# Decayed scores of a linear attention: products cut to blocks, a masked copy of blocks, and signed half differences of the decays

## What was changed

Levels 0 to 4 and the diagonal lie within blocks of 32 tokens. For these TensorE now multiplies only the 32x32 blocks on the diagonal (16 products for 512 tokens), all six into one bank a unit, and the masked copy goes into a compact tile `inner`, 128 columns a head, from which ScalarE spreads four row blocks into `attn`. Levels 5 and 6 are multiplied for their quarter or half of the chunk alone and ScalarE copies them without a mask. The diagonal moves to second place in a head's order. The differences are made in two halves, each with the sign the exponential needs, so the absolute value is gone; they are made two units ahead instead of one, in a ring of 6 instead of 3. The wait for the finished `attn` moves behind the first transposes. Passing `inner` through the callers is left out of the diff.

```diff
--- before.py
+++ after.py
@@ -3550,20 +3550,23 @@
-    SIGNALS = ("hgrn_cleared", "subtracted", "unsigned", "decays_raised", "decayed_pairs", "paired",
-               "placed")
-    RING = 3
-    BANKS = (2, 3, 4, 5)
-    def __init__(self, m, first, last, attention, pairs, q, k, b, attn, e, x):
+    SIGNALS = ("hgrn_cleared", "subtracted", "decays_raised", "decayed_pairs", "paired",
+               "placed", "placed_wide", "spread_out")
+    RING, RING_E = 3, 6
+    WITHIN = (0, LEVELS, 1, 2, 3, 4)
+    WITHIN_BANKS, WIDE_BANKS = (2, 3), {5: 4, 6: 5}
+    def __init__(self, m, first, last, attention, pairs, q, k, b, attn, e, x, inner):
         self.m, self.first, self.last, self.attention = m, first, last, attention
         self.pairs, self.q, self.k, self.b, self.attn, self.e, self.x = pairs, q, k, b, attn, e, x
-        self.units = [(hd, lv) for hd in range(HEADS) for lv in range(LEVELS + 1)]
+        self.inner = inner
+        self.units = [(hd, lv) for hd in range(HEADS) for lv in (*self.WITHIN, 5, 6)]
     def with_signals(self, signals):
-        (self.cleared, self.subtracted, self.unsigned, self.raised, self.decayed_pairs, self.paired,
-         self.placed) = signals
+        (self.cleared, self.subtracted, self.raised, self.decayed_pairs, self.paired,
+         self.placed, self.wide, self.expanded) = signals
     def at(self, u):
@@ -3573,55 +3576,95 @@
     def unit_of(self, a):
         return next(u for u in range(self.first, self.last + 1) if a in self.at(u))
-    def ring(self, t, a):
-        return t[:, a % self.RING, :]
+    def decays(self, a):
+        i = a % self.RING_E
+        return self.e[i // 3][:, i % 3, :]
+    def operands(self, a):
+        return self.x[:, a % self.RING, :]
     def decayed(self, a):
-        return a + 1 - (a + 1) // (LEVELS + 1)
-    def bank(self, a):
-        return self.m.bank[self.BANKS[a % len(self.BANKS)]]
+        return a + 1 - (a + LEVELS) // (LEVELS + 1)
+    def scores(self, a):
+        lv = self.units[a][1]
+        if lv not in self.WITHIN:
+            return self.m.bank[self.WIDE_BANKS[lv]][:, 0:(lv - 4) * P]
+        u = self.unit_of(a)
+        i = sum(self.units[o][1] in self.WITHIN for o in self.at(u) if o < a)
+        return self.m.bank[self.WITHIN_BANKS[u % 2]][:, i * P:(i + 1) * P]
+    def within(self, a):
+        return sum(self.units[i][1] in self.WITHIN for i in range(a + 1))
+    def wide_parts(self, a):
+        return sum({5: 2, 6: 1}.get(self.units[i][1], 0) for i in range(a + 1))
+    def wait_for_bank(self, pe, a):
+        hd, lv = self.units[a]
+        if lv in self.WITHIN:
+            before = self.at(self.unit_of(a) - 2)
+            if len(before):
+                pe.wait_ge(self.placed, self.within(before[-1]))
+        elif hd:
+            pe.wait_ge(self.wide, self.wide_parts(a - LEVELS - 1))
     def wait_until_placed(self, pe):
-        pe.wait_ge(self.placed, HEADS * (LEVELS + 1))
+        pe.wait_ge(self.wide, 3 * HEADS)
+        pe.wait_ge(self.expanded, 4 * HEADS)
+    def by_chunk(self, rows, hd, t0, n):
+        return self.attn[rows, hd, :].rearrange("p (c t) -> p c t", t=P)[:, :, t0:t0 + n]
     def gpsimd(self, pool, u):
         if u == self.first - 1:
             pool.wait_ge(self.attention.kept, MH)
+            pool.memset(self.inner, 0.0).then_inc(self.cleared, 1)
             pool.memset(self.attn, 0.0).then_inc(self.cleared, 1)
     def place(self, dve, a):
         hd, lv = self.units[a]
-        dve.wait_ge(self.paired, a + 1)
+        if lv not in self.WITHIN:
+            return
+        dve.wait_ge(self.paired, 1 + max(o for o in self.at(self.unit_of(a)) if self.units[o][1] in self.WITHIN))
         if a:
-            dve.wait_ge(self.placed, a)
-        dve.copy_predicated(self.attn[:, hd, :].rearrange("p (c t) -> p c t", t=P),
-                            self.pairs[:, lv:lv + 1, :].broadcast_to([P, T // P, P]),
-                            self.bank(a)[:, :].rearrange("p (c t) -> p c t", t=P)).then_inc(self.placed, 1)
+            dve.wait_ge(self.placed, self.within(a) - 1)
+        i = self.WITHIN.index(lv)
+        dve.copy_predicated(self.inner[:, hd, :].rearrange("p (c t) -> p c t", t=32),
+                            self.pairs[:, i:i + 1, :].broadcast_to([P, 4, 32]),
+                            self.scores(a).rearrange("p (c t) -> p c t", t=32)).then_inc(self.placed, 1)
+    def raised_in(self, u):
+        return [*self.at(u + 1), *self.at(u + 2)] if u == self.first - 1 else self.at(u + 2) if u >= self.first else []
     def vector(self, dve, u):
         if u == self.first - 1:
             dve.wait_ge(self.attention.kept, MH)
         if u == self.first:
-            dve.wait_ge(self.cleared, 1)
+            dve.wait_ge(self.cleared, 2)
         for a in self.at(u - 1) if u <= self.last else ():
             self.place(dve, a)
-        for a in self.at(u + 1):
+        for a in self.raised_in(u):
             hd, lv = self.units[a]
             if lv < LEVELS:
                 n = 1 << lv
-                bh = self.b[:, hd, :].rearrange("p (x n) -> p x n", n=2 * n)
-                if a >= self.RING:
-                    dve.wait_ge(self.decayed_pairs, 2 * self.decayed(a - self.RING))
-                dve.tensor_tensor(self.ring(self.e, a).rearrange("p (x n) -> p x n", n=2 * n), bh,
-                                  bh[:, :, n - 1:n].broadcast_to([P, T // (2 * n), 2 * n]), ALU.subtract)\
-                    .then_inc(self.subtracted, 1)
+                early, late = (self.b[:, hd, :].rearrange("p (x h n) -> p x h n", h=2, n=n)[:, :, i, :] for i in range(2))
+                e_early, e_late = (self.decays(a).rearrange("p (x h n) -> p x h n", h=2, n=n)[:, :, i, :] for i in range(2))
+                middle = early[:, :, n - 1:n].broadcast_to([P, T // (2 * n), n])
+                if a >= self.RING_E:
+                    dve.wait_ge(self.decayed_pairs, 2 * self.decayed(a - self.RING_E))
+                dve.tensor_tensor(e_early, middle, early, ALU.subtract).then_inc(self.subtracted, 1)
+                dve.tensor_tensor(e_late, late, middle, ALU.subtract).then_inc(self.subtracted, 1)
         for a in self.at(u + 1):
             hd, lv = self.units[a]
             if lv < LEVELS:
                 half = lambda t, i: t.rearrange("p (x h n) -> p x h n", h=2, n=1 << lv)[:, :, i, :]
-                e, x = self.ring(self.e, a), self.ring(self.x, a)
+                e, x = self.decays(a), self.operands(a)
                 if a >= self.RING:
                     dve.wait_ge(self.paired, a - self.RING + 1)
                 dve.wait_ge(self.raised, self.decayed(a))
@@ -3639,16 +3682,45 @@
     def scalar(self, act, u):
         if u < self.first:
             self.raise_(act, u)
+        if self.first < u <= self.last + 1:
+            units = [*self.at(u - 1), *(self.at(u) if u == self.last else ())] if u <= self.last else []
+            for a in units:
+                self.place_wide(act, a)
+            for a in [*self.at(u - 2), *(self.at(u - 1) if u == self.last + 1 else ())]:
+                self.expand(act, a)
+    def place_wide(self, act, a):
+        hd, lv = self.units[a]
+        if lv == 5:
+            act.wait_ge(self.paired, a + 1)
+            if hd == 0:
+                act.wait_ge(self.cleared, 2)
+            for r in (0, 64):
+                act.activation(self.by_chunk(slice(r, r + 32), hd, r + 32, 32),
+                               self.scores(a)[r:r + 32, :].rearrange("p (c t) -> p c t", t=32), ACT.Copy)\
+                    .then_inc(self.wide, 1)
+        elif lv == 6:
+            act.wait_ge(self.paired, a + 1)
+            act.activation(self.by_chunk(slice(0, 64), hd, 64, 64),
+                           self.scores(a)[0:64, :].rearrange("p (c t) -> p c t", t=64), ACT.Copy)\
+                .then_inc(self.wide, 1)
+    def expand(self, act, a):
+        hd, lv = self.units[a]
+        if lv == self.WITHIN[-1]:
+            act.wait_ge(self.placed, self.within(a))
+            for r in range(0, P, 32):
+                act.activation(self.by_chunk(slice(r, r + 32), hd, r, 32),
+                               self.inner[r:r + 32, hd, :].rearrange("p (c t) -> p c t", t=32), ACT.Copy)\
+                    .then_inc(self.expanded, 1)
     def raise_(self, act, u):
-        for a in self.at(u + 1):
+        for a in self.raised_in(u):
             hd, lv = self.units[a]
             if lv < LEVELS:
-                e = self.ring(self.e, a)
-                act.wait_ge(self.subtracted, self.decayed(a))
-                act.activation(e, e, ACT.Abs).then_inc(self.unsigned, 1)
-                act.wait_ge(self.unsigned, self.decayed(a))
-                act.activation(e, e, ACT.Exp, scale=-1.0).then_inc(self.raised, 1)
+                e = self.decays(a)
+                act.wait_ge(self.subtracted, 2 * self.decayed(a))
+                act.activation(e, e, ACT.Exp).then_inc(self.raised, 1)
     def tensor(self, pe, u):
         if u == self.first:
```

(43 more changed lines are left out.)

## The computation

```python
bc = jnp.cumsum(to_chunks(log_f, HG_DK), axis=3)
def step(S, inp):
    qx, kx, vx, bx = inp
    b_last = bx[:, :, -1:, :]
    o_inter = jnp.einsum('bhck,bhkv->bhcv', qx * jnp.exp(bx), S)
    diff = bx[:, :, :, None, :] - bx[:, :, None, :, :]
    decay = jnp.exp(jnp.where(causal[:, :, None], diff, -jnp.inf))
    A = jnp.einsum('bhtk,bhsk,bhtsk->bhts', qx, kx, decay)
    o_intra = jnp.einsum('bhts,bhsv->bhtv', A, vx)
    S_new = jnp.exp(b_last[:, :, 0, :])[..., None] * S + jnp.einsum('bhsk,bhsv->bhkv', kx * jnp.exp(b_last - bx), vx)
    return S_new, o_inter + o_intra
```

## Baseline

| | before |
|---|---|
| median of 3 runs | 3866.73 us |
| the profiled execution's own time | 3870.64 us |
| its span | 3868.8 us |
| PE busy | 3574.7 us (92%) |
| DVE busy | 1963.3 us (51%) |
| ACT busy | 839.9 us (22%) |
| POOL busy | 1426.7 us (37%) |
| granted clock, mean | 0.961 |

### Its profile

One profiled execution on the slowest core, in us unless ns is written; L12 is line 12 of the kernel. 1 busy time (PEld: TensorE's weight loads), 2 busy tenths in 40 slices (PEclk: granted clock), 3 DMA queues, 4 the chain that ended last, 5 costly groups with the idle time before them and its releaser, 6 DMA issues. The chain is left out here.

```text
span 3868.8 us, 47663 instructions
## 1 busy us (share of the span) xinstructions
PE 3574.7 (92%) x19438; PEld 2862.0 (74%) x19438; DVE 1963.3 (51%) x3131; ACT 839.9 (22%) x1614; POOL 1426.7 (37%) x651
## 2 busy tenths in 40 slices
PE   6897988999998989878999899899999898999998
PEld 2684567888886878767887576788887576788887
DVE  5797654223436656663333367753343477753342
ACT  3212512110002233202100343522000244421001
POOL 2322043225554312124455222244455222344454
PEclk9898989999999999989999899999999999999999
DMA  5453412221113200113332221223332321223332
GB/s 174 140 162 120 151 44 66 66 61 55 66 39 98 60 7 2 66 44 87 93 98 74 75 77 49 55 76 93 98 98 66 91 57 52 61 77 98 95 96 77
DMA packets 399782, 306.17 MB, mean 79 GB/s; under 512 B 11292, under 2 KB 367334, under 8 KB 398983
## 3 DMA queue, kind: packets, MB, share of 16 engines
q1 hardware_dynamic: 397464, 302.61, 25.7%
q10 hardware_dynamic: 2095, 0.44, 0.1%
HBM read 296.73 MB, written 6.29 MB: 78 GB/s over the span
## 5 line engine op out<-in xcount | busy, mean ns | idle before, releaser
L450 POOL TENSOR_TENSOR low<-raw,high 128x1024 fp32r<-128x1024 f32 (+1 forms) x437 | 1049.7, 2402 | 1819.6 <-DVE high L356 1819.6
L519 PE MATMUL scores<-high 128*128 128x512 f32 (+1 forms) x1944 | 741.2, 381 | 74.5 <-DVE low L704 32.3
L519 PE MATMUL scores<-low,high 128*128 128x512 f32 (+1 forms) x1944 | 727.2, 374 | 0.0
L519 PE MATMUL scores<-high,low 128*128 128x512 f32 (+1 forms) x1944 | 725.7, 373 | 0.0
L356 DVE CAST high<-raw 128x1024 fp32r<-128x1024 f32 (+1 forms) x437 | 394.3, 903 | 505.9 <-PE scores L519 263.3
L519 PE MATMUL bank<-high 128*128 128x512 f32 (+1 forms) x1480 | 541.5, 366 | 0.3
L519 PE MATMUL bank<-low,high 128*128 128x512 f32 (+1 forms) x1480 | 538.8, 364 | 0.0
L519 PE MATMUL bank<-high,low 128*128 128x512 f32 (+1 forms) x1480 | 538.1, 364 | 0.0
L519 PEld LDWEIGHTS scores<-high 128*128 128x128 f32 x1944 | 375.5, 193 | 158.1 <-POOL low L450 53.8
L519 PEld LDWEIGHTS scores<-high,low 128*128 128x128 f32 x1944 | 374.7, 193 | 65.3
L519 PEld LDWEIGHTS scores<-low,high 128*128 128x128 f32 x1944 | 376.0, 193 | 61.5 <-issue 1.0
(11 more groups left out here) (633 smaller groups left out, 5065.3 us busy)
## 6 DMA issues: line engine op xcount, KB each, us to landing
raw<-in_mlp_w SPq DMA_DIRECT2D x128, 512.0 KB, 3.9
raw<-in_w_in SPq DMA_DIRECT2D x76, 512.0 KB, 3.8
ring<-in_ada_w SPq DMA_DIRECT2D x32, 1024.0 KB, 7.2
raw<-in_w_gate SPq DMA_DIRECT2D x44, 512.0 KB, 3.7
raw<-in_w_up SPq DMA_DIRECT2D x44, 512.0 KB, 3.7
raw<-in_w_down SPq DMA_DIRECT2D x40, 512.0 KB, 3.4
mix<-in_ada_w SPq DMA_DIRECT2D x16, 1024.0 KB, 6.5
raw<-in_od_w_in SPq DMA_DIRECT2D x29, 512.0 KB, 3.8
```

Of the source, the lines that this page charges most:

```text
L450: pool.tensor_tensor(tile(low, u), tile(raw, u), tile(high, u).bitcast(F32), ALU.subtract)\
L519: mm = pe.matmul(out(p), stationary, moving, start=(k0 + k == 0 and i == 0), stop=(k0 + k == job.kc - 1 and i == len(pairs) - 1))
```

## Expected

The prediction took VectorE's list to bound the levels by keeping TensorE waiting. Per layer, 19 us back less 7 less 1 gave about 11 to 12 us, twice: 3843 us, range 3817 to 3867 us.

## On the chip

The edit saved 1.2% of the run time.

The changed kernel takes 3819.36 us (median of 4 runs, 3812.79 to 3820.65) against 3865.31 us before in the same comparison: a ratio of 0.9878 with a 95% interval of 0.9861 to 0.9896, 46 us less.

The account below looks back on a forecast made before the run.

Parts of the forecast that it names:

- VectorE holds TensorE up: In each layer's levels, VectorE's list keeps TensorE waiting: 15 us idle a layer, and about 8 us lost to the clock.
- the earlier subtraction takes VectorE's wait away: In the levels, subtracting one unit earlier removes most of VectorE's 22.9 us a layer of waiting for ScalarE's exponential.
- 19 of 23 us a layer: In the levels, 19 us of TensorE's 23 us a layer of idle time and clock loss were expected back.
- TensorE pays 7 us a layer for the small products: Level products: +0.4 us for each of 24 levels, wide levels save 3 us a head; about +7 us a layer.
- a 64x64 form: Pricing basis for level products: sixteen 64x64 instructions took 0.65 us, 0.04 us each, so 32 take about 1.3 us.
- the sum: Per layer of the levels: 19 us back, less 7, less 1, about 11 to 12 us won, twice.
- VectorE loses 14 us of work: VectorE, per layer: masked copies 6 us for 23.5, subtractions 23.5 us for about 20; about 14 us less work.
- the absolute value is off the path: ScalarE: dropping Abs saves 28 instructions, roughly balanced by 28 small copies; none sets the end, except four copies.
- TensorE waits 1 to 2 us a layer for the last small copies of ScalarE: Before the states, TensorE awaits four of ScalarE's small copies, costing 1 to 2 us a layer.

## Review

### Why the prediction had the direction and half of the size

It forecast 3843 us, about 22 us faster; the kernel came out at 3819.4, 46 us faster. The time is inside the range of 3817 to 3867 us.

**The main cause** is that the subtractions now run two units ahead of their use, not one, so VectorE no longer stops in the middle of a unit until ScalarE has made the exponential: that wait fell from 22.9 to 0.9 us a layer. With the differences alone changed the kernel took 3840.2 us against 3866.2. The changed kernel with the full subtraction, the absolute value and the distance of one unit put back took 3854.6 us; with the full subtraction and the absolute value but at a distance of two units, 3816.1 us. So the distance is what counts (with the ring of 6 that it needs), and at that distance the signs and halves of the differences are worth nothing measurable; what they would be worth at a distance of one unit no run shows. TensorE gains by it because its level products wait for VectorE's list, and its weight products stand behind them in program order: with the differences alone changed, TensorE's waits for VectorE fell from 16.0 to 10.4 us in a layer.

**That VectorE holds TensorE up, and that the earlier subtraction takes VectorE's wait away: right, size too large.** It counted on getting back 19 of 23 us a layer of idle time and lowered clock. With the differences alone changed, the stretch of the levels in one layer went from 163.1 to 150.3 us, 12.8 us: idle time from 16.9 to 11.0 us, and the granted clock from 0.95 to 0.99; in the other layer it was 11.8 us. Of the 11.0 us that stayed, TensorE spent 6.2 waiting for masked copies to empty its banks, a wait that the prediction does not name.

**That TensorE pays 7 us a layer for the small products: wrong in sign, and the step that spoiled the size.** It priced a level within 32 tokens, now 32 instructions, at 0.04 us each, 1.3 us, from a 64x64 form. A level took 0.27 us in place of 0.89, since the four row blocks of a chunk write to different groups of 32 output partitions and run beside each other: with the order turned so that neighbours share a group, the same instructions took 0.73 us. The Trainium skill, "TensorE: Matmul & The Clock Gate", section "Part 3: Packing small matmuls — row/col tiling", states that small products placed in different 32x32 tiles of the array run concurrently, and that the output's start partition sets the column of the tile. This trace agrees, 0.27 against 0.73 us. All in all TensorE had 18 us a layer less to do, and that was worth about 6 us a layer, where the sum had a loss of 7.

**What the shorter products are worth** could be read neither from the prediction nor from the busy time. Put alone into the kernel before they won nothing (3864.1 against 3865.1 us): PE's idle time rose from 16.9 to 24.8 us in a layer and the granted clock fell from 0.95 to 0.91. In the changed kernel, TensorE work put back by one unused product a step (16 us a layer) cost 11.5 us in all by the medians and 12.7 us by the stretches, 6.4 us a layer. So about a quarter of the gain needs both parts: the short products pay only once VectorE has stopped waiting.

**That VectorE loses 14 us of work: too large, and it did not matter.** It lost 8.6 us a layer (110.45 to 101.86 us busy). The compact masked copies took 7.1 us for 23.6, but up to 2.6 us of a single subtraction was spent behind GpSimd. With each copy made three times, 14 us more of them a layer, the kernel still took 3819.4 us.

**That the absolute value is off the path: right** at a distance of two units (3816.1 us with it). **That TensorE waits 1 to 2 us a layer for the last small copies of ScalarE: right**, 1.5 us.

In the terms of the sum, 19 less 7 less 1, the stretches thus give about 12 us a layer for the differences made ahead, about 6 for the shorter products, and about 4 that no run assigns; they add up to the 23 us a layer that were won.

Of the 46 us, the differences made ahead give 26 alone. Of the other 20, the one unused product a step accounts for 11.5 to 12.7; the rest, 7 to 9 us, is of the order of the intervals and was not told apart. One candidate is the wait for banks: 6.2 us in a layer with the differences alone changed, and none in the changed kernel, whose small steps share a bank and whose copies are short. No run tests it alone.

### What to carry to other kernels

Where an engine does A, hands over, and then needs the answer in the same unit of its program, try moving A one unit earlier before making A, the answer or the work behind it cheaper: here this gave 26 us alone, while removing 18 us of matrix work a layer gave 1 us alone. The engine that is 92% busy is not for that reason the one to relieve; ask whose list sets each unit, and expect the saving on the other engine to turn into idle time and a lower clock. Work that runs while another engine holds yours up anyway is nearly free, and making it smaller wins little: here 14 us more of it a layer left the median where it was.

### What the runs showed of the hardware

- Thirty-two short fp32 instructions (16 products of 128x32 by 128x32) took 0.27 us when neighbours wrote to different groups of 32 output partitions and 0.73 us when they wrote to the same.
- A subtraction of VectorE with two operands in SBUF that began while GpSimd's 2.40 us subtraction ran took 2.24 us in place of 0.42, and ended 0.28 us after GpSimd's; the masked copies from PSUM beside it ran at their usual 0.30 us, also when there were three times as many. The Trainium skill, "SBUF — State Buffer", section "SBUF: two separate sides", describes such an exclusive lock of a port pair that the two engines share; this trace agrees, with 2.24 us.
- More matrix work can cost little: 28 us more of it a layer lengthened the stretch by 10.1 us. PE's idle time went from 12.0 to 3.4 us, and the granted clock from 0.96 to 1.00, its level of 2.4 GHz throughout.
